# Hybrid decoder layer on one core: the low parts of the MLP's weight chunks, formed by a GpSimd subtraction or by an accumulating transfer

### Which function is being tuned?

```python
h = h + jnp.concatenate([y_lru, y_att], axis=-1) @ w_out[i]
u = rmsnorm(h, ln_ffn[i])
g_up, v_up = jnp.split(u @ w_up[i], 2, axis=-1)          # 1024 x 6144
g_up = causal_dwconv(g_up, ffn_conv_w[i], ffn_conv_b[i])
h = h + (jax.nn.gelu(g_up) * v_up) @ w_down[i]           # 3072 x 1024
gate = jax.nn.sigmoid(rmsnorm(h, ln_ple[i]) @ w_ple_gate[i])
h = h + gate * (p[i].astype(h.dtype) @ w_ple_proj[i])
```

### Which lines change?

For the chunks from `C_UP` on ScalarE writes two tiles from `raw`: `whi`, and `wlo` as the negated rounded value (the same activation with a scale of -1). GpSimd no longer computes; once `w_hi` counts both, it issues a transfer that reads the chunk from HBM again and adds it to `wlo` in SBUF. TensorE waits for that transfer's own semaphore `lo_in`, one per buffer, and not for `w_lo`. SyncE loads `raw` again as soon as ScalarE has read it (`w_hi`), from the fifth of these chunks on. The chunks before `C_UP` are made as they were.

```diff
--- before.py
+++ after.py
@@ -221,6 +221,7 @@
         raw_in = [sem(f"raw_in{s}") for s in range(RING)]
         w_hi, w_lo = sem("w_hi"), sem("w_lo")
         chunk_done = sem("chunk_done")
+        lo_in = [sem(f"lo_in{s}") for s in range(RING)]
         x_in = [sem(f"x_in{j}") for j in range(TT)]
         vec_in, gw_in, p_in = sem("vec_in"), sem("gw_in"), sem("p_in")
         half_in = [sem(f"half_in{k}") for k in range(KD + 1)]
@@ -265,9 +266,11 @@
 
         @block.sync
         def _(sp):
-            def load(c, s):
-
-                if isinstance(c, int) and c < 2 * RING:
+            def load(c, s, rest=False):
+
+                if rest:
+                    sp.wait_ge(w_hi, c - (2 * RING - 1))
+                elif isinstance(c, int) and c < 2 * RING:
                     sp.wait_ge(half_lo, 2 * (c - RING) + 3)
                 else:
                     sp.wait_ge(w_lo, c - (2 * RING - 1))
@@ -350,11 +353,13 @@
             load(C_OA + 3, (C_OA + 3) % RING)
             sp.wait_ge(s_done, 2 * STEPS)
             sp.dma_start(ptok[:, :, :], p_t[:, :, :]).then_inc(p_in, 16)
-            with sp.Fori(C_UP // RING, N_CHUNKS // RING) as i:
+            for s in range(RING):
+                load(C_UP + s, s)
+            with sp.Fori(C_UP // RING + 1, N_CHUNKS // RING) as i:
                 for s in range(RING):
-                    load(i * RING + s, s)
+                    load(i * RING + s, s, True)
             for c in range(N_CHUNKS // RING * RING, N_CHUNKS):
-                load(c, c % RING)
+                load(c, c % RING, True)
             for m in range(KD - 1):
                 sp.wait_ge(fin_ok, m + 1)
                 sp.dma_start(out[:, m, :], fin[:, m, :]).then_inc(out_done, 16)
@@ -422,11 +427,9 @@
             pool.wait_ge(prob_ok, 14)
             both_parts(C_OA + 3, 3)
             att_split(2)
-            with pool.Fori(C_UP // RING, N_CHUNKS // RING) as i:
-                for s in range(RING):
-                    lo_part(s + i * RING, s)
-            for c in range(N_CHUNKS // RING * RING, N_CHUNKS):
-                lo_part(c, c % RING)
+            for c in range(C_UP, N_CHUNKS):
+                pool.wait_ge(w_hi, c - (RING - 1))
+                pool.dma_start(wlo[c % RING][:, :], weights[c * P:(c + 1) * P, :], accum_op=ALU.add).then_inc(lo_in[c % RING], 16)
             left = slice(0, T // 2)
             pool.wait_ge(mul_ok, KD)
             nc.gpsimd.tensor_tensor(fin[:, KD - 1, left], sg[:, KD - 1, left], res[:, KD - 1, left], ALU.add).then_inc(left_out, 1)
@@ -436,12 +439,15 @@
         def _(act):
             act.dma_start(lead[:, :], lead_in[:, :]).then_inc(half_in[0], 16)
 
-            def hi_part(c, s, use_done=True):
+            def hi_part(c, s, both=None):
 
                 act.wait_ge(raw_in[s], (c - s) * (16 // RING) if not isinstance(c, int) else 16 * (c // RING))
-                if use_done:
-                    act.wait_ge(chunk_done, c - (RING - 1))
-                nc.scalar.activation(whi[s][:, :], raw[s][:, :], ACT.Copy).then_inc(w_hi, 1)
+                act.wait_ge(chunk_done, c - (RING - 1))
+                if (c >= C_UP) if both is None else both:
+                    nc.scalar.activation(whi[s][:, :], raw[s][:, :], ACT.Copy)
+                    nc.scalar.activation(wlo[s][:, :], raw[s][:, :], ACT.Copy, scale=-1.0).then_inc(w_hi, 1)
+                else:
+                    nc.scalar.activation(whi[s][:, :], raw[s][:, :], ACT.Copy).then_inc(w_hi, 1)
 
             def square_x(j):
 
@@ -685,12 +691,12 @@
                     f = it * 2 + t
                     c = it * 4 + (C_UP + 2 * t)
                     if not early:
-                        hi_part(c + RING, 2 * t)
+                        hi_part(c + RING, 2 * t, True)
                     act.wait_ge(g_out, f + 1)
                     nc.scalar.activation(tmp[:, 2 + t, :], tmp[:, t, :], ACT.Identity, bias=0.0,
                                          scale=vec[:, bass.ds(f + (V_FCW + 2 * FT), 1)]).then_inc(f_tap, 1)
                     if not early:
-                        hi_part(c + RING + 1, 2 * t + 1)
+                        hi_part(c + RING + 1, 2 * t + 1, True)
                     act.wait_ge(f_conv, f * 2 + 2)
                     nc.scalar.activation(tmp[:, 2 + t, :], tmp[:, 2 + t, :], ACT.Gelu_apprx_tanh,
                                          bias=vec[:, bass.ds(f + V_FCB, 1)]).then_inc(f_gelu, 1)
@@ -709,7 +715,7 @@
             with act.Fori(0, 2) as i:
                 for m in range(4):
                     for s in range(3):
-                        hi_part(i * 12 + (C_DN + RING + 3 * m + s), (3 * m + s) % RING)
+                        hi_part(i * 12 + (C_DN + RING + 3 * m + s), (3 * m + s) % RING, True)
                     act.wait_ge(acc_ok, i * 4 + (KD + m - 1))
                     act.wait_ge(res_add, i * 4 + (KD + m + 1))
                     nc.scalar.activation(uhi[:, i * 4 + m, :], res[:, i * 4 + m, :], ACT.Copy,
@@ -1152,9 +1158,12 @@
                 mm(o, ahi, blo, start=False, stop=False)
                 return mm(o, alo, bhi, start=False, stop=stop)
 
-            def channels(c, s, o, vhi, vlo, k0, n_k, start, stop, w0=0, done=True, before=None):
-
-                pe.wait_ge(w_lo, c - (RING - 1))
+            def channels(c, s, o, vhi, vlo, k0, n_k, start, stop, w0=0, done=True, before=None, use=None):
+
+                if use is None and c < C_UP:
+                    pe.wait_ge(w_lo, c - (RING - 1))
+                else:
+                    pe.wait_ge(lo_in[s], (c // RING - (C_UP // RING - 1)) * 16 if use is None else use)
                 for k in range(n_k):
                     if before:
                         before(k)
@@ -1442,7 +1451,7 @@
                     for half in range(2):
                         s = 2 * t + half
                         pe.wait_ge((g_out, v_out)[half], it * 2 + (t - 1))
-                        channels(it * 4 + (C_UP + s), s, mbank[s][:, :], uhi, ulo, 0, KD, True, True)
+                        channels(it * 4 + (C_UP + s), s, mbank[s][:, :], uhi, ulo, 0, KD, True, True, use=it * 16 + 16)
 
             pe.wait_ge(g_out, FT - 1)
             pe.wait_ge(v_out, FT - 1)
@@ -1452,7 +1461,7 @@
                     for s in range(3):
                         pe.wait_ge(act_lo, 8 * (s + 1))
                         channels(i * 12 + (C_DN + 3 * m + s), (3 * m + s) % RING, mbank[4 + m][:, :], acthi, actlo,
-                                 8 * s, 8, s == 0, s == 2)
+                                 8 * s, 8, s == 0, s == 2, use=i * 48 + 16 * ((C_DN + 3 * m + s) // RING - C_UP // RING + 1))
 
             def project(s, t, o, c):
 
@@ -1463,7 +1472,7 @@
 
             pe.wait_ge(p_lo, 2)
             pe.wait_ge(v_out, FT)
-            pe.wait_ge(w_lo, C_PP - (RING - 1))
+            pe.wait_ge(lo_in[C_PP % RING], 16 * (C_PP // RING - C_UP // RING + 1))
             for t in range(TT):
                 last = project(C_PP % RING, t, mbank[t][:, :], slice(0, T))
                 last.then_inc(pp_done if t < TT - 1 else chunk_done, 1)
@@ -1484,7 +1493,7 @@
                     pe.wait_ge(pp_ok, m + 1)
                 channels(C_PG + m, (C_PG + m) % RING, mbank[m][:, :], uhi, ulo, 0, KD, True, True,
                          before={0: gate_first, 1: channel_sum_3}.get(m))
-            pe.wait_ge(w_lo, C_PQ - (RING - 1))
+            pe.wait_ge(lo_in[C_PQ % RING], 16 * (C_PQ // RING - C_UP // RING + 1))
             for t in range(TT - 1):
                 pe.wait_ge(gate_ok, t + 1)
                 project(C_PQ % RING, t, mbank[t][:, :], slice(0, T)).then_inc(pp_done, 1)
```

### Where does the old version spend its time?

One profiled execution on the slowest core, in us unless ns is written; L12 is line 12 of the kernel. 1 busy time (PEld: TensorE's weight loads), 2 busy tenths in 40 slices (PEclk: granted clock), 3 DMA queues, 4 the chain that ended last, 5 costly groups with the idle time before them and its releaser, 6 DMA issues.

```text
span 644.5 us, 8549 instructions
## 1 busy us (share of the span) xinstructions
PE 640.1 (99%) x2925; PEld 531.3 (82%) x2925; DVE 353.6 (55%) x503; ACT 297.8 (46%) x453; POOL 325.0 (50%) x240
## 2 busy tenths in 40 slices
PE   9999999999999999999999999999999999999997
PEld 7887788888888888888888888888888888888886
DVE  4682499978659777655555555555422222222734
ACT  6779944788745454333333333333322222224420
POOL 6673443642326557555555555555555555545430
PEclk9999999999999999999999999999999999999999
DMA  8652225640403333323222232222322222222201
GB/s 314 261 159 87 85 94 139 158 120 1 165 5 127 99 98 131 98 98 98 98 98 98 98 98 97 92 92 94 106 91 94 93 96 95 97 96 99 98 34 65
DMA packets 21480, 68.69 MB, mean 107 GB/s; under 512 B 2512, under 2 KB 3152, under 8 KB 21456
## 3 DMA queue, kind: packets, MB, share of 16 engines
q1 hardware_dynamic: 21168, 68.12, 32.0%
q10 hardware_dynamic: 288, 0.27, 0.1%
HBM read 62.74 MB, written 2.10 MB: 101 GB/s over the span
## 4 chain that ended last, share of the span: by engine, by line
PE 99%; DMA 1%; DVE 0%; issue 0%
PE bank L1151 30%; PE bank L1152 30%; PE bank L1153 30%; PE bank L1347 2%; PE bank L1333 1%; PE bank L1293 1%; PE bank L1197 1%; PE bank L1200 1%; PE bank L1205 1%; DMA lead<-in_lead_in 1%; PE bank L1263 1%; PE bank L1248 0%; PE bank L1314 0%; PE bank L1190 0%; PE bank L1290 0%; DVE fin L1122 0%
## 5 line engine op out<-in xcount | busy, mean ns | idle before, releaser
L383 POOL TENSOR_TENSOR wlo<-raw,whi 128x512 fp32r<-128x512 f32 x106 | 142.7, 1346 | 260.5 <-ACT whi L444 260.1
L444 ACT ACTIVATE whi<-raw 128x1024 fp32r<-128x1024 f32 x102 | 107.5, 1057 | 213.4 <-PE bank L1153 212.8
L1151 PE MATMUL bank<-uhi,whi 128*128 128x512 f32 x488 | 189.8, 389 | 0.0
L1152 PE MATMUL bank<-ulo,whi 128*128 128x512 f32 x488 | 189.8, 389 | 0.0
L1153 PE MATMUL bank<-uhi,wlo 128*128 128x512 f32 x488 | 189.8, 389 | 0.0
L384 POOL TENSOR_TENSOR wlo<-raw,whi 128x512 fp32r<-128x512 f32 x106 | 163.1, 1539 | 0.0
L1151 PEld LDWEIGHTS bank<-uhi,whi 128*128 128x128 f32 x488 | 91.6, 188 | 19.2
L1152 PEld LDWEIGHTS bank<-ulo,whi 128*128 128x128 f32 x488 | 91.6, 188 | 19.1
L1153 PEld LDWEIGHTS bank<-uhi,wlo 128*128 128x128 f32 x488 | 91.6, 188 | 18.8
L1069 DVE SCALAR_TENSOR_TENSOR tmp<-tmp,vec 128x511 f32<-128x511 f32 (+1 forms) x48 | 64.7, 1347 | 27.7 <-ACT tmp L690 24.7
L1151 PE MATMUL bank<-acthi,whi 128*128 128x512 f32 x192 | 74.7, 389 | 0.0
(11 more groups left out here) (215 smaller groups left out, 806.0 us busy)
## 6 DMA issues: line engine op xcount, KB each, us to landing
raw<-in_weights SPq DMA_DIRECT2D x106, 512.0 KB, 3.3
res<-in_x_t SPq DMA_DIRECT2D x8, 256.0 KB, 5.6
xtok<-in_x SPq DMA_DIRECT2D x4, 512.0 KB, 8.7
raw<-in_weights SPq DMA_DIRECT2D x7, 256.0 KB, 6.6
out<-fin SPq DMA_DIRECT2D x7, 256.0 KB, 2.0
k_more<-kT SPq DMA_DIRECT2D x6, 256.0 KB, 4.9
kT<-kT SPq DMA_DIRECT2D x3, 256.0 KB, 4.2
ptok<-in_p_t SPq DMA_DIRECT2D x1, 512.0 KB, 3.4
```

The lines of the kernel that those rows point to most:

```text
L383: nc.gpsimd.tensor_tensor(wlo[s][:, 0:CW // 2], raw[s][:, 0:CW // 2], whi[s][:, 0:CW // 2].bitcast(F32), ALU.subtract)
L444: nc.scalar.activation(whi[s][:, :], raw[s][:, :], ACT.Copy).then_inc(w_hi, 1)
L1151: mm(o, ahi, bhi, start=start, stop=False)
L1152: mm(o, ahi, blo, start=False, stop=False)
```

### How long did it take before?

| | before |
|---|---|
| time, median of 3 runs | 646.69 us (646.65 to 646.99) |
| span of the profiled execution, first to last instruction | 644.5 us |
| TensorE matmul busy | 640.1 us (99%) |
| VectorE busy | 353.6 us (55%) |
| ScalarE busy | 297.8 us (46%) |
| GpSimd busy | 325.0 us (50%) |
| read from HBM | 62.74 MB |
| moved by the DMA engines | 68.69 MB, mean 107 GB/s |
| granted TensorE clock, mean | 1.000 |

### What was predicted before the run?

The prediction took TensorE to set the time, busy in all of 330 us from 230 to 560 us. Adding a 3.2 us wait to 646.7 gave 649.9 us; it predicted 649.8 us, range 646.8 to 659.

### What happened to the run time?

New time over old: 1.014, so slower.

The changed kernel takes 655.32 us (median of 3 runs, 654.65 to 659.03) against 646.69 us: the ratio is 1.014, with a 95% interval of 1.0099 to 1.0182. It is slower by 8.6 us. The profiled execution took 654.65 us, its span is 652.8 us against 644.5 us, so it shows 8.3 us of the loss. The runs of the changed kernel spread over 4.4 us, those of the kernel before over 0.3 us.

The account below looks back on a forecast made before the run.

Parts of the forecast that it names:

- the sum: Whole kernel: 646.7 us before the change plus a 3.2 us wait at the first MLP chunk gives 649.9 us.
- TensorE sets the time, and nothing it waits for gets shorter: From 230 to 560 us TensorE is busy throughout; removing GpSimd's subtractions shortens nothing; faster by over 0.2% has chance 0.03.
- The cost lies at the first MLP chunk, whose preparation cannot start early: MLP entry: transfer has 3.7 us, is estimated at 7 us, lands at 197.2 us; TensorE waits 3.2 us.
- Everything later is shifted as a whole, a slow landing is hidden in the steady state: After the first MLP chunk: no further loss, as buffers come free three chunks, 16.3 us, before their turn.
- The margin of three chunks: Steady state: a buffer comes free three chunks, 16.3 us, before its turn, hiding a slow landing.
- ScalarE's later work, and with it the low parts of the activations, hides behind the first wait: MLP entry: `uhi` at 193.65 starts up to 2 us later, also delaying `ulo`, needed at about 196.7; no added cost.
- The DMA engines keep up unless an addition costs over 2.4 times a plain load: Long stretch: DMA share 0.29 before; at three times the cost, demand 1.16 and some 50 us more, chance 6%.

### Why was the prediction right in its direction and short in its size?

The forecast was slower, 649.8 us within 646.8 to 659; 655.32 us was measured, a loss of 8.6 us where 3.1 were forecast. The measured time lies in the range thanks to its width: no term of the sum leads that far, and the half clock, about a fifth of the loss, was in none.

**The main cause.** The accumulating transfer of the first MLP chunk lands 8.2 us after its issue where TensorE had left it 3.5 us. So the MLP starts 4.8 us late, and then TensorE runs 3.4 us at half clock, which costs 1.6 us more. The addition is the larger part of it: with the same 82 transfers overwriting instead of adding, so that the low part is left out of the result, the kernel took 648.26 us, 7.1 us less. With only the first four chunks by transfer the kernel took 653.0 us against 646.72 for the kernel before, 6.3 us of the 8.6; with these four subtracted on GpSimd and the other 78 by transfer it took 649.26 us.

**TensorE sets the time, and nothing it waits for gets shorter: right.** GpSimd lost 164 us of work and VectorE 64 us, and no matmul started earlier for it. Before, TensorE was busy through the whole stretch, so there was nothing to gain.

**The cost lies at the first MLP chunk, whose preparation cannot start early: right in place, too small in size.** The forecast let the transfer start at 190.2 us, gave it 3.7 us, took 7 us for its landing and summed a wait of 3.2 us. The 7 us were an estimate at about twice a plain load's 3.3 us, with no row for an addition behind it. Issue came at 190.44 us and the landing took 8.2 us, so the MLP started 4.8 us late. Two causes make 8.2 us. One is the addition: overwriting instead of adding, with all else the same, landed in 4.6 us. The other is SyncE's loads into `raw`. The change releases the first of them as soon as ScalarE has read the buffer, and it is issued at 190.3 us, just ahead of the transfer, where it used to follow the subtraction and was issued at 191.99; the next follows at 194.5 us, while the transfer is under way. With these loads held back the transfer landed in 5.6 us, but the kernel still took 654.41 us (651.35 to 655.3), because the clock was halved after the shorter pause too, and a later wait grew from 0.9 to 1.9 us and brought a half clock of its own. The forecast did not ask what the earlier release would collide with. The Trainium skill, page "DMA: Bandwidth & Descriptors", section "Issuing engines are not separate DMA queues", says that transfers from ScalarE, SyncE and GpSimd run on the same 16 DMA engines and interleave; the 8.2 and 5.6 us here agree.

**The half clock after the pause: missing from the sum, 1.6 us.** The granted clock was 1.00 until TensorE had stood still, and then matmuls started 0.43 us apart, where the full clock has 0.23, from 199.3 until 202.7 us. The Trainium skill, page "TensorE: Matmul & The Clock Gate", part "The HAM clock gate", says that the clock is set by how busy the engine has lately been; the trace agrees with half the rate after the pause. A pause need not bring it: after a pause of 1.0 us, in the run that overwrites instead of adding, the clock stayed at 1.00. The term also varies. With only the first four chunks by transfer it cost 2.5 us after a pause of 4.0 us, and one run of the changed kernel took 659.03 us at a mean clock of 0.992, against 654.65 us at 0.997.

**"Everything later is shifted as a whole, a slow landing is hidden in the steady state": nearly right, 1.5 us missing.** In the long stretch of 330 us TensorE stood idle for 1.15 us, and from start to start of its matmuls it lost 1.5 us there, in two waits. These, at 239 and 246 us, belong to the eighth and ninth chunk of the MLP. There ScalarE does not round as soon as a buffer is free: the rounding stands behind the work on the first MLP tile, which needs the norm's factor. The eighth chunk was rounded at 228.62 us, its transfer issued at 231.07 and landed 8.2 us later, just after TensorE had come to it. The margin of three chunks was taken from the steady state and used for a place that does not have it. With the transfers overwriting instead of adding these waits did not occur.

**ScalarE's later work, and with it the low parts of the activations, hides behind the first wait: right.** VectorE formed the pair at 196.38 us instead of 194.82, before TensorE had started at all.

**The DMA engines keep up unless an addition costs over 2.4 times a plain load: right.** It cost 2.0 times a copy of the same bytes from the same queue (37.6% against 18.6% of the span). Against SyncE's plain loads the factor is about 2.1 by the DMA share of the long stretch, which rose by 0.61 where the loads of the same bytes had 0.29. It reached 0.90, and no lasting shortage came of it.

### What carries over to other kernels?

Moving work from an idle engine to a transfer trades a short chain for a long landing. That is free where a ring gives it some chunks of lead, and it is paid in full at the first chunks of a stage, so look for the places with the least lead and keep the old way there. When a wait is loosened, ask which transfer it sets free and what that one then stands in front of. A pause of a matmul engine that was never idle can cost more than its length: here a half clock worth 1.6 to 2.5 us followed the pauses of 1.9 us and more and none followed those of 1.0 and 1.2 us. So shortening a pause need not bring this back.

### What did the runs show of the hardware that was not expected?

- An accumulating transfer from HBM into SBUF took the DMA engines 2.0 times as long as a copy of the same bytes from the same queue (37.6% and 18.6% of the span for 43 MB), and GpSimd was busy 0.87 us per issue with the addition, 0.53 us per issue of the copy. The landing of such a transfer ranged from 5.3 to 8.9 us within the one trace of the changed kernel.
- The clock was halved after pauses of 4.7, 4.0, 2.1 and 1.9 us in the profiled executions, which cost 1.6, 2.5, 1.6 and 1.7 us, and stayed at 1.00 through pauses of 1.0 us (the copy) and 1.2 us (first four chunks subtracted). In one execution with the reloads held back it stayed at 1.000 on average, and the time was 4 us shorter than in the two at 0.995. The mean clock is not all of the spread: the 19 runs of the kernel before reach from 646.22 to 649.35 us, and the slowest had a mean of 1.000.
- VectorE became faster without any change to its work: its convolution step over 128 x 511 fell from 1347 to 751 ns once GpSimd no longer computed beside it, and it stayed slow in the run where only four chunks went by transfer (1308 ns, and 156.8 us busy from 230 to 560 us against 156.65 before and 110.5 in the full change). TensorE was busy all through that stretch before, so this had nothing to shorten there. The row of the kernel before:

```profile
L1069 DVE SCALAR_TENSOR_TENSOR tmp<-tmp,vec 128x511 f32<-128x511 f32 (+1 forms) x48 | 64.7, 1347 | 27.7 <-ACT tmp L690 24.7
```
